# A decoder layer with sparse attention on eight cores: constants and indexer weights loaded without a wait, and row statistics taken half by half

**Profiler page.** One profiled execution on the slowest core, in us unless ns is written; L12 is line 12 of the kernel. 1 busy time (PEld: TensorE's weight loads), 2 busy tenths in 40 slices (PEclk: granted clock), 3 DMA queues, 4 the chain that ended last, 5 costly groups with the idle time before them and its releaser, 6 DMA issues.

```text
span 1136.5 us, 20768 instructions; the slowest of 8 cores (1122.5 to 1136.5 us)
## 1 busy us (share of the span) xinstructions
PE 1060.1 (93%) x6773; PEld 465.0 (41%) x6773; DVE 675.7 (59%) x1195; ACT 515.8 (45%) x715; POOL 340.2 (30%) x798
## 2 busy tenths in 40 slices
PE   3798999999999979998988999999999999999996
PEld 1343444344333434343333444444444444444443
DVE  0456967875887898887968968523322432342233
ACT  1376678896976784675722445500330033003200
POOL 5265646652430352002236955201000100110011
PEclk9898989999998999998999999999999999999999
DMA  9874448777287668956377877922441254125010
GB/s 118 136 93 58 57 57 168 149 149 171 112 156 122 84 76 123 210 122 199 100 224 239 281 268 233 309 96 75 149 151 71 75 175 158 39 74 186 1 56 38
DMA packets 35801, 152.19 MB, mean 134 GB/s; under 512 B 5360, under 2 KB 5616, under 8 KB 29424
## 3 DMA queue, kind: packets, MB, share of 16 engines
q1 hardware_dynamic: 28800, 115.59, 30.2%
q0 software_dynamic: 6896, 35.28, 24.4%
HBM read 152.57 MB, written 54.53 MB: 182 GB/s over the span
## 4 chain that ended last, share of the span: by engine, by line
PE 83%; issue 4%; DMA 4%; DVE 4%; ACT 2%; POOL 1%; SPq 0%; DVEq 0%; ACTq 0%; POOLq 0%
PE psum L852 43%; PE psum L1020 19%; PE psum L958 5%; PE psum L994 5%; PE psum L942 3%; PE psum L905 3%; PE psum L922 2%; DMA sgr<-g_scr 1%; DMA convw<-conv_w_t 1%; ACT ptile L1095 1%; ACT rtmp L1063 1%; DMA w_o<-w_o_b 1%; DMA xT<-x_t 1%; PE psum L1003 1%; PE psum L894 0%
## 5 line engine op out<-in xcount | busy, mean ns | idle before, releaser
L852 PE MATMUL psum<-mT,wup 128*128 128x512 bf16 x1024 | 223.1, 379 | 0.6 <-ACT rt L1146 0.6
L1020 PE MATMUL psum<-w_dn,upT 128*128 128x512 bf16 x1024 | 221.7, 379 | 0.0
L1146 ACT ACTIVATE rt<-psum 128x512 bf16<-128x512 f32 x128 | 76.3, 597 | 298.0 <-PE psum L852 297.9
L1095 ACT ACTIVATE ptile<-psum 128x1024 bf16<-128x1024 f32 (+3 forms) x160 | 135.9, 893 | 59.5 <-PE psum L942 59.3
L1020 PEld LDWEIGHTS psum<-w_dn,upT 128*128 128x128 bf16 x1024 | 100.2, 98 | 120.8
L852 PEld LDWEIGHTS psum<-mT,wup 128*128 128x128 bf16 x1024 | 99.8, 98 | 119.4 <-issue 0.7
L1420 DVE TENSOR_TENSOR upT<-rt 128x512 bf16<-128x512 bf16 x128 | 60.3, 476 | 137.3 <-ACT rt L1146 137.3
L1457 POOL TENSOR_SCALAR mv<-mv 128x1 f32<-128x1 f32 (+1 forms) x36 | 19.1, 530 | 404.0 <-DVE mv L1165 388.5
L1173 DVE SCALAR_TENSOR_TENSOR xr<-xr,psum 128x512 f32<-128x512 f32 x64 | 42.6, 682 | 139.8 <-PE psum L1020 137.3
L1299 DVE TENSOR_SCALAR_CACHE_REDUCE junk<-score,tk 128x512 bf16<-128x512 f32 (+6 forms) x70 | 107.7, 1539 | 25.0 <-POOL tk L1500 16.5
L852 PE MATMUL psum<-xT,w_gs 128*128 128x512 bf16 x512 | 121.7, 384 | 0.3 <-ACT sgs L1121 0.3
(11 more groups left out here) (112 smaller groups left out, 1284.8 us busy)
## 6 DMA issues: line engine op xcount, KB each, us to landing
wup<-w_up_b SPq DMA_DIRECT2D x32, 1024.0 KB, 5.8
g_scr<-sgs SPq DMA_DIRECT2D x32, 512.0 KB, 6.5
sgr<-g_scr SPq DMA_DIRECT2D x32, 512.0 KB, 5.1
w_dn_b<-w_down POOLq DMA_DIRECT2D x16, 512.0 KB, 9.9
w_up_b<-w_up POOLq DMA_DIRECT2D x16, 512.0 KB, 7.7
w_dn<-w_dn_b SPq DMA_DIRECT2D x8, 1024.0 KB, 11.9
xr<-x SPq DMA_DIRECT2D x16, 512.0 KB, 6.1
h_scr<-nn SPq DMA_DIRECT2D x16, 512.0 KB, 5.9
```

Source lines behind the costliest of these rows:

```text
L852: i = nc.tensor.matmul(p, w(c), x[:, c, :], start=(c == 0), stop=(c == n - 1))
L1020: i = nc.tensor.matmul(b.f32, k.upT[f][:, t * 128:(t + 1) * 128], k.w_dn[f // 4][:, f % 4, half * 512:(half + 1) * 512], start=(f == 0), s ...
L1095: nc.scalar.activation(out=k.ptile[:, a % RING, :, 0:n], in_=ps.both(u + (0,), n), func=AF.Exp, scale=0.125).then_inc(*done.on(("exp", m, ...
L1146: nc.scalar.activation(out=k.rt[n % 3], in_=ps.of(u).f32, func=AF.Relu).then_inc(*done.on(u))
```

**Timings so far.**

- median of the runs: 1137.6 us
- profiled execution: 1137.53 us, span 1136.5 us
- spans of the eight cores: 1122.5 to 1136.5 us
- TensorE busy: 1060.1 us (93%)
- VectorE busy: 675.7 us (59%)
- ScalarE busy: 515.8 us (45%)
- GpSimd busy: 340.2 us (30%)
- chain that ended last: PE 83%, issue 4%, DMA 4%, DVE 4%

**Computes.**

```
z = x @ W_in                       # gates, conv inputs, q, k, v, q_idx, k_idx, w_idx
y_A = B_gate * causal_conv3(C_gate * u)
I[t,s] = sum_h w[t,h] relu(q_idx[t,h] . LN(k_idx[s]))   # indexer, causal
y_B = attention of each query over its top 256 keys by I
mix = (sum_br sigmoid(gate_br) * (y_br @ P_br)) @ W_o
h  = LayerNorm(alpha * x + mix)
x' = LayerNorm(alpha * h + W_down relu(W_up h)^2)
# x (8, 2048, 1024) f32, d_ff 4096, 8 heads of 64, 8 indexer heads of 64
```

**Change tried.** Two waits are removed: SyncE issues the constants, and GpSimd the four loads of the query indexer's weights, without waiting for the first two pieces of x. And `bn_stats` of a row's half is issued right behind the residual of that half, where both stood behind both residuals. The order of the units on each engine stays as it is.

```diff
-    def stats(r, st, mv, name, t):
-        for q in range(2):
-            v.wait_ge(*done.at(("res" + name, t, q)))
-            nc.vector.bn_stats(out=st[:, q * 6:(q + 1) * 6], in_=r[:, q * 512:(q + 1) * 512]).then_inc(*done.on(("st" + name, t)))
+    def stats(st, mv, name, t):
         v.wait_ge(*done.now())
...
             b.free(done, ("res" + name, t, half))
+            v.wait_ge(*done.now())
+            nc.vector.bn_stats(out=k.st[t % 2][:, half * 6:(half + 1) * 6], in_=r[:, half * 512:(half + 1) * 512]).then_inc(*done.on(("st" + name, t)))
...
         elif u == ("load", "w_qi"):
-            for piece in range(2):
-                p.wait_ge(*k.x_in[0][piece].at("in"))
             for j in range(4):
                 load(k.w_qi[j], k.w_qi_d[j].rearrange("p (c n) -> p c n", c=NCH), k.qi_in[j])
...
         if kind == "const":
-            for piece in range(2):
-                sp.wait_ge(*k.x_in[0][piece].at("in"))
             for dst, src in ((k.ident, k.ident_d), (k.ident2, k.ident2_d), (k.ikg, k.ikg_d), (k.ikb, k.ikb_d), (k.triT, k.triT_d), (k.negtri, k.negtri_d), (k.pow2, k.pow2_d), (k.convw, k.convw_d)):
                 nc.sync.dma_start(out=dst, in_=src).then_inc(*k.const_in.on("all", 16))
```

More of the change, by code:

```diff
@@ L1398, in dve_program @@
             residual(t, "1", 2.0 * ALPHA, u, k.xr_in[t % 3].at(("in", t)))
-            stats(k.xr[t % 3], k.st[t % 2], k.mv[t % 2], "1", t)
+            stats(k.st[t % 2], k.mv[t % 2], "1", t)
             v.wait_ge(*k.w_in_s["lnp1"].at("in"))
@@ L1424, in dve_program @@
             residual(tt, "2", ALPHA, u, k.hr_in[tt % 3].at(("in", tt)))
-            stats(k.xr[tt % 3], k.st[tt % 2], k.mv[tt % 2], "2", tt)
+            stats(k.st[tt % 2], k.mv[tt % 2], "2", tt)
             v.wait_ge(*k.w_in_s["lnp2"].at("in"))
```

**Effect.** New time over old: 0.9942, so faster.

| | before | after |
|---|---|---|
| median of the runs | 1136.4 us | 1129.85 us (1126.97 to 1131.36) |
| profiled execution, span of its slowest core | 1136.5 us | 1128.4 us |
| spans of its eight cores | 1122.5 to 1136.5 us | 1116.8 to 1128.4 us |
| mean granted clock, median core of each die | 0.979, 0.977 | 0.984, 0.982 |

The ratio of times is 0.9942, 95% interval 0.9922 to 0.9963: 6.6 us less, between 4.2 and 8.9 us. The median of 1137.6 us given further up is of the first three runs of the kernel before, the 1136.4 us here of all six. In some executions cores of one die show a lower granted clock (0.96 and less) than the others and the kernel takes longer, up to 1268 us before; the ratios leave out those in which a whole die is slowed, and the averages over the cores leave out all of them, unless said otherwise.

What follows compares the result with a forecast made beforehand. The prediction took the head to be bound by a chain of loads and small operations, not TensorE's rate. Sum: 1137.6 - 8 (head) - 0.6 (tail) = 1129 us, range 1122 to 1136.

Steps and rivals of the forecast that it cites:

- The main cause: Head: VectorE waits for the last constant before block 0's key statistics; without that wait the key transposes start 10 to 12 us earlier.
- the head's: Head: of the earlier key transposes, 46.65 - 38.5, about 8 us, is kept at block 1's key product and lasts to the end.
- the tail's 0.6 us: Tail: first half's statistics move into the 6 us wait for the second half, taking 0.64 us off the last tile's chain.
- one common price: Head: constants and indexer weights both issued without waiting for x, with a single gain of about 8 us given.
- the next product in TensorE's order: Head: block 1's key product, at 46.65 us before, comes due at 35 to 37 us and needs x block 1.
- these loads issued 4.7 us sooner: Head: x block 1's last piece, issued 4.7 us earlier into a saturated queue, lands 1 to 4 us sooner, at 37 to 40.
- hidden under TensorE everywhere else: Outside the last tile: the moved statistics change nothing in the time, being hidden under TensorE.
- The other side: Head: constants and weights crowd first x, product some 4 us late, later load wait worse; about 1139 us, no separate chance.

**Why the prediction was right.**

Forecast were 8.6 us less, from 1137.6 to 1129 us, with a range of 1122 to 1136; measured were 1129.85 us, 0.9942 of before (0.9922 to 0.9963), which is 6.6 us less (between 4.2 and 8.9). The main cause is the one that was named. Two of the terms were sized too large: the head's by some 2.6 us, and the tail's 0.6 us, of which nothing could be seen in the time. That the time still came within 1 us of the forecast is in part luck: the forecast starts from 1137.6 us, the median of three runs of the kernel before, and all six gave 1136.4.

**The main cause: VectorE stood in front of the last constant.** Before, the constants were issued behind the first half of x, the last was in at 28.7 us, and only then could VectorE begin with block 0's key statistics, whose matmuls had ended at 16.7 us. TensorE idled 10.7 us for the keys. Now VectorE begins at 18.09 us and the key transposes start at 25.93 us instead of 36.91. With the constants' wait alone removed the average core was 6.6 us faster, as much as with the whole change. With the wait of the query indexer's weights alone removed it was 2.2 us slower, as the last constant then took 17.0 us in the fuller queue instead of 13.3. The Trainium skill says the same in "DMA: Bandwidth & Descriptors", section "Issuing engines are not separate DMA queues": loads of different engines run on the same 16 DMA engines and interleave. The 17.0 against 13.3 us agrees with it.

**Removing the weights' wait brought nothing that could be seen.** The forecast gave the two removed waits one common price and didn't ask what each was worth. With both gone the key transposes start 3.7 us sooner than with the constants' alone gone (average of the cores), as GpSimd is done sooner with issuing loads. But TensorE then waits for x block 1, which lands no sooner. By the last q projection of block 0 the median core was 6.3 us ahead of before with the constants' wait alone removed, and 5.4 us with the whole change.

**Only part of the head's gain is kept, because x block 1 isn't there.** The forecast was that the next product in TensorE's order would come due at 35 to 37 us and x land at 37 to 40 us. TensorE did stop, at 33.2 to 34.1 us, and x landed at 37.3 to 39.5 us, over the eight cores. So it stopped sooner than forecast: from the transposes to this point took 8.1 us, where it took 9.5 to 10.9 us before, behind the long idle stretch. The wait is 3.8 to 5.5 us. The forecast also had these loads issued 4.7 us sooner and landing 1 to 4 us sooner; they were issued 6.3 us sooner on average (6.8 us on the slowest cores) and landed 1.2 us sooner. That this wait is the bound was shown by moving the four loads ahead of 1 MB of weights: the wait was gone and the average core was another 7.3 us faster.

**Missed: what the new wait does to the clock.** The forecast kept all of 46.65 - 38.5 = 8 us. At the product itself 7 us were won (39.60 for 46.65). Behind the idle 5.5 us the same 32 matmuls took 2.08 us where they took 1.21 before, and the clock granted in the 37 to 60 us stretch was 0.86 (0.93 before), a mix of the levels of 1.2 and 2.4 GHz. From the start of this product to the start of the last q projection of block 0 (at 51.11 us before) it took 6.0 to 7.1 us over the cores; it took 4.5 us before. It also took 4.5 us, with a clock of 1.00 in the 37 to 60 us stretch, with the constants' wait alone removed (where TensorE waits for x at most 0.7 us) and with the loads of x block 1 moved ahead. So by the last q projection 3.7 to 7.7 us were left, 5.4 in the median: the head term, 8 us in the forecast, was some 2.6 us too large.

**Missed: the statistics.** The forecast took one of two operations, 0.64 us, off the end. The chain got 0.40 us shorter, 1.58 for 1.98 us, because the remaining statistics now follow a residual whose write they have to wait for: 0.79 us from start to start, where before the first half's statistics started 0.60 us behind that residual, as they needed only the first half's residual. The forecast also had the move hidden under TensorE everywhere else. In the stage of the first norm TensorE's wait for the residual grew from 2.9 to 3.3 us on the slowest core, and on every core. The move alone measured 1.0000 (0.9979 to 1.0021).

**Why the sum still came out.** The shift at the head is about 5.4 us, the average core's gain over all runs 6.6. The 1.2 us between them lie inside the measured interval of 4.2 to 8.9 us. What comes behind the head differs from core to core: in the profiled executions core 0 came 5.2 us sooner than before to a stop of TensorE at 82 us and had lost all of it by the stop's end at 90 us, while core 5 ended 19.3 us ahead. TensorE's granted clock was higher in the mean over all runs and cores, 0.984 for 0.980, and core 5 had 0.984 for 0.974. That the clock gives the missing us is argued from these, not shown by a run of its own.

**The other side.** Slower by a later load wait was thought possible, at 1139 us, if the first x came 4 us later and x block 1 no sooner. The first x did land later, by 1.2 to 2.5 us (each core compared with itself, by the start of its product), x block 1 landed only 1.2 us sooner on average, and nothing behind it outweighed the head.

**What to carry to other kernels.**

Small constants that an in-order engine needs early go ahead of the bulk loads: eight loads of 224 KB in all, issued behind half of the first x, held the key transposes up by 5 to 8 us and the kernel by 6.6 us. When a wait is removed, look for the next load in the consumer's order and ask when it lands in a full queue. Issuing everything sooner didn't make it land sooner here, and removing the weights' wait gave nothing that could be seen; putting what is needed next first in the queue did (it doubled the gain, 13.9 for 6.6 us on the average core). Measure the removal of each wait by itself. And an idle stretch on TensorE can be dearer than its length: behind the 3.8 to 5.5 us of waiting for x the work up to the last q projection took 1.5 to 2.6 us longer, at the lower clock.

**What the runs showed of the hardware.**

- Issuing a load sooner into a full queue changed little (the DMA queue that brings x and the weights took 80% of the 16 engines' time in the first 60 us before, 84% after). The last piece of x block 1 was issued at 16.9 to 18.0 us before and landed at 39.4 us on average over the cores. With the constants' wait alone removed it was issued at 17.7 to 18.6 us and landed at 38.1 us; with the weights' wait alone removed, at 11.2 us and 37.8 us; with both removed, at 11.2 us and 38.2 us. Put ahead of 1 MB of weights it was issued at 9.1 us and landed at 30.9 us.
- DMA issue on GpSimd is compute time lost: 12 loads took 6.4 us of it, and a small operation of the norm stood behind them, some 3 us of the key transposes' start (29.16 for 25.93 us, on different cores).
- TensorE stops at one point of the program, between 72 and 96 us, for 2.2 to 8.5 us, with no wait in the profile, on every core of all six kernels' traces. In the changed kernel's core 0 this is 81.5 to 90.0 us, and an instruction load of 16 KB falls in its second half, while weight copies take all of the DMA engines. The stretch of 86 to 90 us, by queue:

```profile
q0 software_dynamic: 32, 0.52, 97.4%
q8 instruction: 1, 0.02, 2.7%
```

In 81.6 to 86 us there was none. In each of the 48 traces (six kernels, eight cores) one such packet falls there, and TensorE goes on 0.7 to 1.5 us after it ends; the stop is long where the packet starts late (in the changed kernel 0.2 us into the stop of 2.7 us on core 3, 5.3 us into the stop of 8.5 us on core 0). In "Runtime: NRT & Kernel Launch", section "Instruction fetch mechanics", the Trainium skill calls the cost of crossing a 16 KiB boundary of the instructions "mostly hidden". Here up to 8.5 us weren't, if this is the cause: the timing speaks for it, but no run took the copies away.
